# Sums of squares behind the second mixer dealt over GpSimd and VectorE, and a projection that waits for parts of a weight tile

### What does this kernel compute?

```python
    mixed = jnp.concatenate([rms_norm(out_a, group_norm_a[l]),
                             rms_norm(out_b, group_norm_b[l])], axis=-1) @ w_out[l]
    x = x + rms_norm(mixed, norm_mix_post[l])
    h = rms_norm(x, norm_ffn_pre[l])
    f = (jax.nn.silu(h @ w_gate[l]) * (h @ w_up[l])) @ w_down[l]
    x = x + rms_norm(f, norm_ffn_post[l])
```

### What does the change do?

GpSimd adds squares 0 and 1 before it splits the first feed-forward unit, and 2 and 3, then 0 and 2, behind it. VectorE adds squares 4 and 5 between the joins of tiles 6 and 7. TensorE takes the four products with ones in the order 4, 0, 6, 7. In the projection's last two units TensorE waits for each quarter of `w_lo` instead of for the whole tile. The square of tile 0 for the next norm goes to PSUM bank 5 instead of to `mo`, and a buffer moves from bank 5 to bank 4.

```diff
@@ square_of @@
             if ni == N_FPRE:
-                return mo[:, c, :]
+                return mo[:, c, :] if c else bank[5][:]
@@ GpSimd @@
-            for u in range(U_WO2 + 4 + SPL, U_GU3 + 1):
+            for u in range(U_WO2 + 4 + SPL, U_GU3):
                 one(u)
-            for k, (a, b) in enumerate(((0, 1), (2, 3), (0, 2), (4, 5))):
-                pool.wait_ge(n_sq, N_POST * KC + (2, 4, 4, 6)[k])
-                if k == 2:
-                    pool.wait_ge(sq_add, 2)
-                one_, two_ = square_of(N_POST, a), square_of(N_POST, b)
-                pool.tensor_tensor(one_, one_, two_, ALU.add).then_inc(sq_add, 1)
+
+            def add_squares(a, b):
+                pool.wait_ge(n_sq, N_POST * KC + b + 1)
+                first, second = square_of(N_POST, a), square_of(N_POST, b)
+                pool.tensor_tensor(first, first, second, ALU.add).then_inc(sq_add, 1)
+            add_squares(0, 1)
+            one(U_GU3)
+            add_squares(2, 3)
+            pool.wait_ge(sq_add, 2)
+            add_squares(0, 2)
             one(U_GU3 + 1)
@@ TensorE, w_out_b @@
                 for m in range(4, KC):
                     v = u + m // 2
-                    pe.wait_ge(split_ready, v + 1)
                     if m >= 6:
                         pe.wait_ge(res, KC + m - 5)
                     for c in range(4, 8):
+                        if c < 7:
+                            pe.wait_ge(low_quarter, 3 * v + c - 3)
+                        else:
+                            pe.wait_ge(split_ready, v + 1)
                         last = out_mm(banks[m], v % SPL, m, c, oub_hi)
                     last.then_inc(unit_done if m % 2 else g_half, 1)
-                for k, c in enumerate((0, 4, 6, 7)):
-                    if c < 6:
-                        pe.wait_ge(sq_add, 3 + k)
+                for k, c in enumerate((4, 0, 6, 7)):
+                    if c == 4:
+                        pe.wait_ge(sq_pair, 1)
+                    elif c == 0:
+                        pe.wait_ge(sq_add, 3)
                     else:
                         pe.wait_ge(n_sq, N_POST * KC + c + 1)
                     last = pe.matmul(bank[7][:], ones, square_of(N_POST, c), start=k == 0, stop=k == 3)
@@ VectorE @@
             for m in range(KC):
                 join(m)
+                if m == 6:
+                    dve.wait_ge(n_sq, N_POST * KC + 6)
+                    dve.tensor_tensor(square_of(N_POST, 4), square_of(N_POST, 4), square_of(N_POST, 5), ALU.add).then_inc(sq_pair, 1)
@@ third_square @@
-                dve.tensor_tensor(bank[5][:] if c < KC - 1 else total_of(N_FPRE), square_of(N_FPRE, 0) if c == 1 else bank[5][:],
-                                  square_of(N_FPRE, c), ALU.add).then_inc(n_acc, 1)
+                dve.tensor_tensor(bank[5][:] if c < KC - 1 else total_of(N_FPRE), bank[5][:], square_of(N_FPRE, c), ALU.add).then_inc(n_acc, 1)
             for c in range(2):
-                b = bank[7 - 2 * c]
+                b = bank[7 - 3 * c]
```

More of the change, by code:

```diff
@@ L298, in two_blocks @@
         t_sq, t_add, t_std, t_rec, t_gain = (sem("t_" + n) for n in ("sq", "add", "std", "rec", "gain"))
-        h_turned, h_kept, x_pool, sq_add = sem("h_turned"), sem("h_kept"), sem("x_pool"), sem("sq_add")
+        h_turned, h_kept, x_pool = sem("h_turned"), sem("h_kept"), sem("x_pool")
+        sq_add, sq_pair = sem("sq_add"), sem("sq_pair")
         gain_zero, gain_t, gain_ready, const_r, xt_done, x_ready, trig, trig_a = (
```

### What did one profiled run look like?

How to read it: one execution, slowest core, us unless ns; L and a number is a source line. 1 busy time by engine, 2 the same in 40 slices (tenths; PEclk the granted TensorE clock), 3 DMA queues, 4 the chain that set the end, 5 groups by cost and what they waited for, 6 DMA issues and landing times.

```text
span 2096.1 us, 25934 instructions
## 1 busy us (share of the span) xinstructions
PE 1975.1 (94%) x8917; PEld 1607.7 (77%) x8917; DVE 955.6 (46%) x1189; ACT 515.1 (25%) x935; POOL 1455.8 (69%) x1670
## 2 busy tenths in 40 slices
PE   7999999998999989789999999999898779999998
PEld 6788888777777877677778888876677658888886
DVE  6433330587755477656443222017776564333101
ACT  3211100343344432440111110012555432111101
POOL 5787777877756656438777777666665657777776
PEclk9999999999999999999999999999999989999999
DMA  5233322332111223002333333224100012333322
GB/s 168 88 100 93 97 100 91 84 88 82 51 51 51 62 70 91 31 0 91 91 91 99 100 91 100 100 85 96 31 21 22 19 51 81 99 91 100 110 91 80
DMA packets 256182, 164.44 MB, mean 78 GB/s; under 512 B 30204, under 2 KB 245310, under 8 KB 255982
## 3 DMA queue, kind: packets, MB, share of 16 engines
q1 hardware_dynamic: 254304, 157.90, 25.7%
q10 hardware_dynamic: 1806, 5.58, 0.7%
HBM read 161.33 MB, written 2.13 MB: 78 GB/s over the span
## 4 chain that ended last, share of the span: by engine, by line
PE 77%; DVE 10%; POOL 6%; issue 3%; ACT 2%; DMA 0%; ACTq 0%; DVEq 0%; POOLq 0%
PE bank L830 12%; PE bank L831 12%; PE bank L832 12%; PE bank L1132 4%; PE bank L1133 4%; PE bank L1134 4%; PE bank L950 3%; PE bank L952 3%; PE bank L951 3%; POOL w_lo L677 3%; PE bank L1028 2%; PE bank L945 2%; PE bank L947 2%; PE bank L946 2%; DVE work L2404 1%
## 5 line engine op out<-in xcount | busy, mean ns | idle before, releaser
L677 POOL TENSOR_TENSOR w_lo<-raw,w_hi 128x256 fp32r<-128x256 f32 x1192 | 949.3, 827 | 24.9
L673 POOL TENSOR_SCALAR w_hi<-raw 128x1024 fp32r<-128x1024 f32 x298 | 322.2, 1081 | 420.3 <-PE bank L832 160.5
L830 PE MATMUL bank<-u_hi,w_hi 128*128 128x512 f32 x1040 | 407.6, 392 | 3.6 <-DVE u_lo L2258 2.7
L832 PE MATMUL bank<-u_hi,w_lo 128*128 128x512 f32 x1040 | 405.7, 390 | 0.0
L831 PE MATMUL bank<-u_lo,w_hi 128*128 128x512 f32 x1040 | 405.6, 390 | 0.0
L830 PEld LDWEIGHTS bank<-u_hi,w_hi 128*128 128x128 f32 x1040 | 195.8, 188 | 46.6 <-issue 4.0
L832 PEld LDWEIGHTS bank<-u_hi,w_lo 128*128 128x128 f32 x1040 | 195.8, 188 | 41.1
L831 PEld LDWEIGHTS bank<-u_lo,w_hi 128*128 128x128 f32 x1040 | 195.8, 188 | 41.0 <-issue 0.7
L1132 PE MATMUL bank<-u_hi,w_hi 128*128 128x512 f32 x464 | 193.9, 418 | 2.3 <-DVE u_lo L2258 1.5
L1133 PE MATMUL bank<-u_lo,w_hi 128*128 128x512 f32 x464 | 182.4, 393 | 0.0
L1134 PE MATMUL bank<-u_hi,w_lo 128*128 128x512 f32 x464 | 182.3, 393 | 0.0
(11 more groups left out here) (527 smaller groups left out, 3477.1 us busy)
## 6 DMA issues: line engine op xcount, KB each, us to landing
raw<-in_w_in SPq DMA_DIRECT2D x52, 512.0 KB, 3.7
raw<-in_ffn_w_gate SPq DMA_DIRECT2D x44, 512.0 KB, 3.7
raw<-in_ffn_w_up SPq DMA_DIRECT2D x44, 512.0 KB, 3.7
raw<-in_ffn_w_down SPq DMA_DIRECT2D x44, 512.0 KB, 3.3
raw<-in_w_gate SPq DMA_DIRECT2D x22, 512.0 KB, 3.7
raw<-in_w_up SPq DMA_DIRECT2D x22, 512.0 KB, 3.7
raw<-in_w_down SPq DMA_DIRECT2D x22, 512.0 KB, 3.2
raw<-in_w_branch SPq DMA_DIRECT2D x12, 512.0 KB, 3.4
```

The source lines that it names most:

```text
L673: pool.tensor_scalar(w_hi[:, s, :], raw[:, k, :], 1.0, 1.0, ALU.mult, ALU.mult).then_inc(hi_done, 1)
L677: pool.tensor_tensor(w_lo[:, s, c], raw[:, k, c], w_hi[:, s, c].bitcast(F32), ALU.subtract).then_inc(low_quarter if quarter < 3 else split ...
L830: pe.matmul(outs[:, 0:n], wh, rhs_hi[:, c, :], start=(c == 0), stop=False)
L832: last = pe.matmul(outs[:, 0:n], wl, rhs_hi[:, c, :], start=False, stop=(c == KC - 1))
```

### How long did it take before?

| what | before |
|---|---|
| median of three runs | 2096.12 us |
| the profiled execution's own time | 2097.89 us |
| its span in the profile | 2096.1 us |
| mean granted TensorE clock | 0.982 |
| TensorE (PE) busy | 1975.1 us, 94% |
| VectorE (DVE) busy | 955.6 us, 46% |
| ScalarE (ACT) busy | 515.1 us, 25% |
| GpSimd (POOL) busy | 1455.8 us, 69% |
| idle of TensorE before it took up the last two units of the projection | 1.91 us |
| idle of TensorE before the four products with ones | 2.68 us |
| idle of TensorE before the feed-forward part | 8.34 us |

### What was expected?

TensorE's waits of 1.91 us for a split tile and 2.68 us for GpSimd's additions bound it; 2.3 or 4.3 us at the products plus 0.3 us summed to about 3.2 us: 2092.9 us, range 2090.5 to 2095.4.

### What happened to the run time?

Change in run time: -0.19%.

The changed kernel took 2092.99 us, the median of 22 runs (2091.08 to 2095.11); the kernel before took 2097.35 us over its 22 runs (2095.86 to 2098.88). The ratio is 0.9981, with a 95% interval of 0.9974 to 0.9987: 0.19% less time, about 4.0 us.

The account below looks back on a forecast made before the run.

Parts of the forecast that it names:

- the term for the square in PSUM: Next norm's addition of squares 0 and 1: reading PSUM, it loses its 1.1 us of waiting, worth about 0.3 us.
- the 0.2% that was held most likely: Whole kernel's time: within 0.2% chance 0.69, faster by over 0.2% chance 0.28, slower by over 0.2% chance 0.03.
- The quarter waits take nearly all of the 1.91 us stall away: Projection's last units: TensorE follows the splitting by quarters, 0.70 us each; projection ends near 1702.1 instead of 1704.1.
- VectorE doesn't gain from that: VectorE's joins run back to back to 1703.1; with the new addition, 1.2 us, join 7 and its square end near 1706.4.
- GpSimd's last needed addition ends near 16.4 us from the mark: Ahead of the four products: GpSimd's last needed addition ends near 1705 instead of 1707.9.
- The products begin 2.4 us sooner: Four products with ones: first starts near 1704.4 instead of 1706.76; gain 4.3 us at full clock, 2.3 with the clock falling.
- The sum of about 3.2 us: Whole kernel's gain: 2.3 or 4.3 us at the four products, by the clock, and about 0.3 us for the square addition.
- The strongest way to the other side: VectorE's addition held up behind two of GpSimd's, join 7 2 us later, clock still falling: TensorE later, at 2097.5 us.

### Why was the prediction right?

The forecast was 2092.9 us, a gain of 3.2 us; the kernel took 2092.99 us, a gain of 4.0 us by the ratio (2.7 to 5.5 us by its interval). The direction and the path were right; the term for the square in PSUM was mis-sized. That the time came within 0.1 us is luck: the forecast was taken from a time before of 2096.12 us (three runs), which is 2097.35 us over 22, and the gain was forecast about 1 us too small. The two errors cancel. The measured change, 0.19%, lies just inside the 0.2% that was held most likely, and its interval (0.13 to 0.26%) reaches beyond.

**The main cause.** The time falls because the four products with ones, behind which root, reciprocal, gain and the whole feed-forward part wait, start 2.55 us sooner: 15.64 instead of 18.19 us from the last unchanged product with ones. Before, the first of them waited for three of GpSimd's four additions in a row (5.17 us for the four), begun only when a weight tile had been split. With one of the four ahead of that split and one on VectorE, and whole-tile waits left in place, the products start 2.1 us sooner (16.06) in a trace with the clock at full speed in the projection, and only 0.5 us sooner (17.68) in one where it had fallen there; over 11 runs that kernel took 2094.40 us where before took 2097.75 (ratio 0.9983, 0.9974 to 0.9992). With nothing but the waits for quarters of a weight tile (the quarter waits) it took 2095.64 (ratio 0.9991, 0.9982 to 1.0). The whole change: 2092.96 (0.9981, 0.9972 to 0.999). The intervals overlap, so that the parts overlap is read from the traces, not from these times. The rest of the gain is the four products themselves, which took 0.37 us less in one trace and 1.79 us less in another by the clock alone, and the square in PSUM, 0.62 and 0.94 us: behind the mark 3.54 us in the first trace and 5.28 in the second, with the measured 4.0 us between them.

**The quarter waits take nearly all of the 1.91 us stall away, and the projection ends 2 us sooner.** Right: a wait of 0.29 us is left of it, and its last product starts 2.04 us sooner.

**VectorE doesn't gain from that, as its joins run back to back and its new addition, 1.2 us, comes before the last join.** Right, but the 1.2 was a middle between 0.7 us and the 1.77 us of another addition, and in part luck: the same addition took 1.60 to 1.87 us in the three traces without quarter waits. (The addition of 1.77 us was called one from SBUF to SBUF; it read both operands from SBUF and wrote to PSUM.) The last square started 16.95 us from the same mark, 17.00 before. This is why the two parts overlap. The quarter waits alone brought 2.01 us up to the feed-forward part (30.28 instead of 32.29), since GpSimd's four additions moved forward as a block. Put on top of the additions dealt over GpSimd and VectorE they brought 0.43 us (27.95 instead of 28.38, both at full clock in the projection and in the products): GpSimd's split, with an addition ahead of it, starts only 0.4 us sooner (9.83 instead of 10.23 us from the mark), so VectorE's addition is held for 1.19 us instead of 1.60. The prediction's own sum took the start of the products from VectorE and so did not count the 2 us twice.

**GpSimd's last needed addition ends near 16.4 us from the mark.** 0.3 us short: it ended at 16.71, as its last addition, begun while VectorE's was still running, took 1.60 us; the one ahead of it took 1.27, and the four of before 1.27 to 1.31.

**The products begin 2.4 us sooner, and the gain is 2.3 us if the clock falls as before, 4.3 if not; either may happen.** The start came 2.55 us sooner, behind an idle of 2.17 us where 2.3 was expected. Two lengths, by the clock, were seen for one code: up to the feed-forward part 2.92 us in one trace (5.43 us from first product to root, clock 0.50) and 4.34 us in another (4.01 us, clock 1.00), against a trace of before with the clock low (5.80 us). The lower figure is 0.6 us above the forecast 2.3. The sum of about 3.2 us gave no weights for the two cases, whose middle with the 0.3 us of the square is 3.6, so its closeness shows little.

**The addition of the next norm's squares loses 1.1 us of waiting by reading PSUM, worth about 0.3 us.** The step that was mis-sized. The addition went from 1.77 to 0.69 us as forecast, but the stretch from the start of the feed-forward part to its product with ones went from 18.51 us to 17.89, 17.57 and, with this part alone, 17.52: 0.6 to 1.0 us. Of the 1.1 us of waiting 0.3 had been counted. Before, TensorE began three of its steps at 1727.19, 1729.11 and 1731.03, 1.92 us apart, each 0.05 us behind VectorE's low part for it; after, they came 1.82 to 1.83 us apart from the third on (1720.09, 1721.91, 1723.73), so it had stood behind VectorE and now ran at its own pace. The timings do not show this gain (ratio of this part alone 1.0001, 0.9992 to 1.001), and in one execution, in which the clock was low for 5.9 us or more of the stretch, it took 18.95 us; so its worth in a typical run stays open within 1 us.

The strongest way to the other side, VectorE's addition held up behind two of GpSimd's, did not come: in five traces it took 1.18 to 1.87 us, ending 0.55 us behind the end of the first of the two.

What else stays open: how often the clock falls. Behind the 1.9 us stall in the projection it fell in two of five traces of kernels that have the stall, and in none of three that don't; a fall moved the start of the products by 1.6 us. In the four products it fell in three of three traces with 2.7 us of idle before them, in one of two with 2.1 to 2.2, and in none of three with 0.6. The change removes nearly all of the first wait and shortens the second to 2.1 to 2.2 us. Its quarter waits work both ways here: without them the second wait is 0.6 us, and the feed-forward part began at 28.38, where the whole change had 27.95 in one trace and 29.37, with a fall, in the other. The times do not decide what they are worth in a typical run (ratio 0.9983 to before without them, 0.9975 to 0.9992; 0.9981 with them), and eight traces are few.

### What carries over to other kernels?

Before adding up what two removed waits bring, find which wait ends last once one of them is gone: here waits of 1.9 and 2.7 us hung on the same chain, and two cures that brought the products forward by 2.0 and 2.1 us alone (at full clock in the projection) brought 2.55 us together. An engine that must wait for its next duty anyway has room for an addition: VectorE had idled 1.07 us ahead of its last join. One of two operands in PSUM kept VectorE's addition at 0.69 us beside GpSimd, where two in SBUF cost 1.18 to 1.87. Making one engine finish sooner can also lengthen its next idle, and the clock may fall behind it: look at both. Compare traces from a mark just ahead of the change, and stretches at the same granted clock: two executions of one code differed by 1.4 us over four products.

### What did the hardware show?

The granted clock fell to 0.50 (1.2 GHz) behind a stall of 1.90 us, 1.5 us after TensorE had gone on at 1.00 (2.4 GHz), and stayed there for about 3.4 us of dense products (1693.0 to 1696.4); in another execution of the same code, with the same stall, it stayed at 1.00. The Trainium skill, "TensorE: Matmul & The Clock Gate", Part 1, says that TensorE's clock has these two levels and that when it rises varies from run to run; these traces agree on both (in the feed-forward part it rose 3.1 us into the stretch in one and more than 5.9 us into it in another), and show the same for the fall.

VectorE's addition with both operands in SBUF, started while GpSimd was adding, took 1.18, 1.19, 1.60, 1.62, 1.77 and 1.87 us, and with one operand in PSUM 0.69 us beside the same GpSimd work. The Trainium skill, "SBUF — State Buffer", section "Who interferes with whom", says that a VectorE instruction with two SBUF inputs contends with a GpSimd instruction that reads SBUF, and one with at most one SBUF input, outside the two-port perf modes, does not; by these rows, the trace agrees. GpSimd's two additions beside VectorE's new one, apart, in the first trace of the whole change:

```profile
1700.38 1.27 POOL L796 TENSOR_TENSOR work<-work 128x512 f32<-128x512 f32 x1
...
1701.73 1.60 POOL L796 TENSOR_TENSOR work<-work 128x512 f32<-128x512 f32 x1
```

VectorE's addition ended at 1702.20, 0.55 us behind the end of the first (1701.65). It was 0.55 us in all five traces of that addition, and 0.56 us for the one of 1.77 us. That is less than the 0.69 us that the shortest VectorE addition with both operands in SBUF takes in this trace. GpSimd's second addition, begun while VectorE's was still running, took 1.59 to 1.60 us in all five, where the first took 1.27 to 1.30, so the cost falls on both engines. (GpSimd's spans are rough in this profile.)
